# Seven half-size products for the embedding gates of a ten-stage network, with reworked mLSTM inputs, expert loads and output store

**Profiler page.** One profiled execution on the slowest core, in us unless ns is written; L12 is line 12 of the kernel. 1 busy time (PEld: TensorE's weight loads), 2 busy tenths in 40 slices (PEclk: granted clock), 3 DMA queues, 4 the chain that ended last, 5 costly groups with the idle time before them and its releaser, 6 DMA issues. The chain is left out here.

```text
span 5900.4 us, 97463 instructions
## 1 busy us (share of the span) xinstructions
PE 4985.5 (84%) x40401; PEld 2637.2 (45%) x40401; DVE 2376.1 (40%) x3825; ACT 1195.4 (20%) x2176; POOL 627.2 (11%) x481
## 2 busy tenths in 40 slices
PE   7998779868988576996889989999499998967698
PEld 5554323224457432322333479999244443312243
DVE  2345520023126662002634756666643532533341
ACT  1223101012212310101422312222211213411111
POOL 0000100010000040001220000000221332311100
PEclk9999889988989787998899999999799999988899
DMA  4111286662335427675332342332501223667620
GB/s 154 51 51 47 85 302 216 249 243 61 104 102 153 150 86 302 241 276 206 88 96 81 121 98 63 75 70 47 221 29 50 82 89 141 212 234 277 227 84 34
DMA packets 579796, 810.57 MB, mean 137 GB/s; under 512 B 174368, under 2 KB 333600, under 8 KB 578920
## 3 DMA queue, kind: packets, MB, share of 16 engines
q1 hardware_dynamic: 515480, 638.54, 32.8%
q0 software_dynamic: 26240, 95.43, 4.7%
q10 hardware_dynamic: 37712, 71.35, 3.3%
HBM read 1366.67 MB, written 199.82 MB: 265 GB/s over the span
## 5 line engine op out<-in xcount | busy, mean ns | idle before, releaser
L158 PE MATMUL ri_acc<-xT,ri_w 128*128 128x512 f32 (+1 forms) x576 | 254.4, 601 | 12.0 <-DMA ri_w<-in_even_w_in 12.0
L648 PE MATMUL na_acc<-xT,na_w 128*128 128x512 f32 x448 | 215.4, 628 | 14.7 <-ACT na_q L716 7.0
L158 PE MATMUL mi_acc<-xT,mi_w 128*96 128x512 f32 (+1 forms) x512 | 223.3, 596 | 0.0
L4480 PE MATMUL le_gp<-le_g,xT 128*128 128x512 f32 x512 | 220.9, 592 | 0.0
L158 PEld LDWEIGHTS ri_acc<-xT,ri_w 128*128 128x128 f32 (+1 forms) x576 | 109.0, 191 | 157.2 <-issue 145.0
L213 PE MATMUL hi_acc<-hi_T,hi_S 128*128 128x512 f32 x384 | 170.0, 592 | 0.0
L780 DVE SCALAR_TENSOR_TENSOR na_e<-na_s,na_bs 128x256 f32<-128x256 f32 (+1 forms) x96 | 47.1, 491 | 292.1 <-PE na_t L674 253.1
L1757 PE MATMUL moe1e_y_ps<-moe1e_wd,moe1e_hT 128*32 128x512 f32 x1280 | 149.4, 609 | 13.9 <-DMA moe1e_wd<-in_exp_w_down 9.3
L1757 PE MATMUL moe0e_y_ps<-moe0e_wd,moe0e_hT 128*32 128x512 f32 x1280 | 149.0, 608 | 14.0 <-DMA moe0e_wd<-in_exp_w_down 11.9
L1736 PE MATMUL moe0e_u_ps<-moe0w_wu,moe0e_xb 128*32 128x512 f32 x1280 | 144.4, 604 | 18.1 <-DMA moe0w_wu<-in_exp_w_up 9.1
L1840 DVE TENSOR_TENSOR moe0e_hy<-moe0e_hy,moe0e_u_ps 128x512 f32<-128x512 f32 x20 | 13.7, 687 | 352.7 <-ACT moe0e_hy L1806 352.7
(11 more groups left out here) (780 smaller groups left out, 9788.6 us busy)
## 6 DMA issues: line engine op xcount, KB each, us to landing
moe0w_wu<-in_exp_w_up SPq DMA_DIRECT2D x80, 2048.0 KB
xT<-in_exp_w_gate SPq DMA_DIRECT2D x80, 2048.0 KB
x_tm<-in_exp_w_gate SPq DMA_DIRECT2D x80, 2048.0 KB
moe0e_wd<-in_exp_w_down SPq DMA_DIRECT2D x80, 2048.0 KB
moe1w_wu<-in_exp_w_up SPq DMA_DIRECT2D x80, 2048.0 KB
moe1e_wd<-in_exp_w_down SPq DMA_DIRECT2D x80, 2048.0 KB
scratch_rk_f<-ri_out POOLq DMA_DIRECT2D x8, 2048.0 KB, 7.0
sc_rx<-scratch_rk_f SPq DMA_DIRECT2D x32, 512.0 KB, 4.8
```

Of the source, the lines that this page charges most:

```text
L158: mm = pe.matmul(self.acc[i % 2][0:n, h * BANK:(h + 1) * BANK], self.wbuf[i % 3][:, k, 0:n], self.rhs[:, k, h * BANK:(h + 1) * BANK], star ...
L648: mm = pe.matmul(acc[:, h * BANK:(h + 1) * BANK], wt[:, u, :], xT[:, u, h * BANK:(h + 1) * BANK], start=(u == 0), stop=(u == KD - 1))
L4480: mm = pe.matmul(gp[:, n % 2, h * BANK:(h + 1) * BANK], xT[:, k, n * P:(n + 1) * P], g[:, k, h * BANK:(h + 1) * BANK], start=(k == 0), sto ...
```

**Starting point.**

| what | value |
|---|---|
| time, median of 3 runs | 5903.64 us (5903.53 to 5908.01) |
| profiled execution, its own time | 5902.24 us |
| its span, first to last instruction | 5900.4 us |
| mean granted TensorE clock | 0.917 of full speed |
| PE busy | 4985.5 us (84%) |
| DVE busy | 2376.1 us (40%) |
| ACT busy | 1195.4 us (20%) |
| POOL busy | 627.2 us (11%) |

**Computes.**

```python
def layer_embedding(x, p, ple_w, ple_norm, ple_gate):   # twice, at the end of the third and fourth layer
    e = rms_norm(p @ ple_w, ple_norm)                   # (1024 x 256) @ (256 x 1024)
    return x + e * sigmoid(x @ ple_gate)                # (1024 x 1024) @ (1024 x 1024)

def mlstm_mixer(x, w_in, conv_w, conv_b, w_qkv, ...):   # second layer
    xm, z, gates, q_mem = jnp.split(x @ w_in, [768, 1536, 1552], axis=-1)   # 16 gate columns
    xc = silu(conv5(xm) + conv_b)
    q, k = xc_h @ w_qkv[0], xc_h @ w_qkv[1] * 192 ** -0.5     # 4 heads of 192
    v = xm_h @ w_qkv[2]

def moe(x, ...):                                        # first and second layer
    # a router picks 2 of 16 experts for each token; then, in blocks of tokens of one expert
    hb = silu(xb @ w_gate[e]) * (xb @ w_up[e])
    return hb @ w_down[e]
```

**Patch.**

- Layer embeddings: each pair of token tiles goes through seven products of half size (four matmuls each) on sums of blocks, in place of eight. VectorE makes the sums of the gate weights once, GpSimd those of the rows for each pair; ScalarE copies partial products out of PSUM, VectorE adds them. Gate values are handled in pieces of 512 columns. The scheme is the one that the output projections already use (class TokenPairs).
- The output is stored tile by tile from within the last layer embedding, and the copying stage is gone.
- mLSTM inputs: 14 tiles, all 128 wide. The gate columns become 16 matmuls of 32 weight columns by 512 tokens, with four quarters of the columns added up by 8 more. The q, k and v products go by pairs of heads: 128 rows of each head whole, and the remaining 64 of both heads on two halves of TensorE. Results pass through one ring of four PSUM banks and four SBUF buffers. The scaling of k moves from the copies to the weights.
- Experts: the rows of x are stored from the normalization, tile by tile; the first gate weights, the down weights of two streams and, in the first layer, the first up weights are asked for earlier. The load that brings x back stands ahead of the last load of down weights.
- In a delta-rule scan, eight matmuls go by head and then by direction, in place of direction and then head.

The diff, cut:

```diff
...
-    def __init__(self, s, x_tm, xT, w_gate, w_up):
-        self.w_gate, self.w_up = w_gate, w_up
+    def __init__(self, s, x_tm, xT, w_gate, w_up, w_down, first_up=None):
+        self.w_gate, self.w_up, self.w_down = w_gate, w_up, w_down
         KD, F = w_gate.shape[1] // P, w_gate.shape[2]
         in_half = lambda x, b: x[:, b * KD // 2:(b + 1) * KD // 2, :].rearrange("p n (c f) -> p (n c) f", f=F)
         self.wg = [in_half(x, b) for x in (x_tm, xT) for b in range(2)]
-        self.wu = [s.sb(f"wu{b}", [P, KD, F]) for b in range(STREAMS)]
+        self.up_is_there = first_up is not None
+        self.wu = [first_up.got if b == 0 and self.up_is_there else s.sb(f"wu{b}", [P, KD, F]) for b in range(STREAMS)]
...
     def load_gate(self, sp, b, e):
         sp.dma_start(self.wg[b][:], self.w_gate.rearrange("e (k p) f -> e p k f", p=P)[e]).then_inc(self.gate_loaded[b], 16)
 
     def load_up(self, sp, b, e):
         sp.dma_start(self.wu[b][:], self.w_up.rearrange("e (k p) f -> e p k f", p=P)[e]).then_inc(self.up_loaded[b], 16)
+
+    def load_down(self, sp, b, e):
...
+class EarlyUp:
+
+
+    def __init__(self, s, w_up):
+        self.w = w_up.rearrange("e (k p) f -> e p k f", p=P)[0]
+        self.got = s.sb("up", [P, w_up.shape[1] // P, w_up.shape[2]])
+        self.loaded = s.sem("up_loaded")
+
+    def load(self, sp):
+        sp.dma_start(self.got[:], self.w).then_inc(self.loaded, 16)
 
...
         assert lo.shape[2] == 2 * BANK
         KH = self.KH
-        self.S = s.sb("S", [P, 4, KH, P])
+        if room is None:
+            self.S = s.sb("S", [P, 4, KH, P])
+            self.part = s.sb("part", [P, 4, BANK])
+        else:
+            wide = room[:].rearrange("p k f -> p (k f)")
+            self.S = wide[:, 0:4 * KH * P].rearrange("p (j k t) -> p j k t", j=4, k=KH)
+            self.part = wide[:, 4 * KH * P:4 * KH * P + 4 * BANK].rearrange("p (j f) -> p j f", j=4)
...
+                if first_up is not None:
+                    first_up.load(sp)
+                if x_rows is not None:
+                    for n in range(NT):
+                        sp.wait_ge(normed, n + 1)
+                        sp.dma_start(x_rows[n * P:(n + 1) * P], x_tm[:, n, :]).then_inc(rows_stored, 16)
+                    sp.wait_ge(rows_stored, 16 * NT)
...
+                early.load_gate(sp, 0, 0)
+                if not early.up_is_there:
+                    early.load_up(sp, 0, 0)
                 early.load_up(sp, BACKWARD, E - 1)
...
-                early.load_gate(sp, 0, 0)
+                early.load_down(sp, 0, 0)
+                early.load_down(sp, BACKWARD, E - 1)
                 sp.wait_ge(experts_made, 1)
...
-                begin = [0, *inner, E - 1]
-                load(wd, w_down, down_loaded, begin, None)
+                for b, e in enumerate(inner, 1):
+                    sp.dma_start(wd[b][:], w_down.rearrange("e (k p) f -> e p k f", p=P)[e]).then_inc(down_loaded[b], 16)
...
-                next_down(TURNS - 1, None, 0, even)
                 sp.wait_ge(gates, 2 * TURNS)
                 sp.dma_start(x_tm[:], x_rows.rearrange("(n p) d -> p n d", p=P)).then_inc(x_back, 16)
+                next_down(TURNS - 1, None, 0, even)
                 sp.wait_ge(x_back, 16)
 
...
     C, T = qT_out.shape
-    NT = C // QC
+    NT = C // P
...
     w_v = w_in.rearrange("(k p) f -> p k f", p=P)
     G0 = 2 * C
-    M0 = G0 + 4 * HEADS
-    tiles = [w_v[:, :, i * QC:(i + 1) * QC] for i in range(NT)]
-    tiles += [w_v[:, :, C + i * P:C + (i + 1) * P] for i in range(C // P)]
+    M0 = G0 + GATES
...
+    RING = 4
+    extras = {4: [("f", 0, 0, 0), ("f", 0, 0, 1)], 5: [("f", 0, 1, 0), ("f", 0, 1, 1)], 7: [("f", 1, 0, 0), ("f", 1, 0, 1)],
+              8: [("f", 1, 1, 0), ("f", 1, 1, 1)]}
+    by_token = [("t", g, c) for g in range(2) for c in range(NC)]
+    for n, first, last in ((6, 0, 3), (9, 3, 6), (10, 6, 9), (11, 9, 12), (12, 12, 14), (13, 14, 16)):
+        extras[n] = by_token[first:last]
+    order = [u for n in range(N) for u in extras.get(n, [])]
+    ring = ExtraUnits(order, RING)
...
+        ep = s.ps("ep", [P, RING, BANK])
+        lp, quarters = ep[:, 0:2, :], po[:, 0, :]
+        gp = ep[:, 2, 0:NC * GATES].rearrange("p (n f) -> p n f", n=NC)
...
+                def gate_logits():
+                    pe.wait_ge(wg_loaded, 16)
+                    pe.wait_ge(zeros, 1)
+                    for hf in range(T // BANK):
+                        half = slice(hf * BANK, (hf + 1) * BANK)
+                        for k in range(KD):
+                            part = slice(k % 4 * QUARTER, (k % 4 + 1) * QUARTER)
+                            mm = pe.matmul(lp[part, hf, :], wgate[:, k, :], xT[:, k, half], start=(k < 4), stop=(k >= KD - 4))
+                        mm.then_inc(halves, 1)
+
+                def gate_rows():
+                    pe.wait_ge(pick_made, 3)
+                    for n in range(NC):
+                        pe.wait_ge(halves_kept, n * P // BANK + 1)
+                        mm = pe.matmul(gp[:, n, :], quarters[:, n * P:(n + 1) * P], pick[:], start=True, stop=True)
+                    mm.then_inc(gates, 1)
+
...
+                def by_feature(u):
+                    _, pair, which, half = u
+                    k = ring.first[u]
+                    a, b, both = (ep[:, (k + j) % RING, :] for j in range(3))
+                    x = xc[:, 3 * pair:3 * pair + 3, half * BANK:(half + 1) * BANK]
+                    even, odd = wf[:, which, 2 * pair, :], wf[:, which, 2 * pair + 1, :]
+                    rest = wp[:, which, pair, :]
+                    pe.wait_ge(silu, 3 * pair + 3)
+                    free(k)
+                    pe.matmul(a, even[:, 0:P], x[:, 0, :], start=True, stop=False)
+                    free(k + 1)
+                    pe.matmul(b, odd[:, 0:P], x[:, 2, :], start=True, stop=False)
+                    pe.matmul(a, rest[low, 0:P], x[low, 1, :], start=False, stop=True)
+                    pe.matmul(b, rest[high, 0:P], x[high, 1, :], start=False, stop=True).then_inc(extra, 1)
+                    free(k + 2)
+                    pe.matmul(both[low], even[:, P:DH], x[:, 0, :], start=True, stop=False)
+                    pe.matmul(both[high], odd[:, P:DH], x[:, 2, :], start=True, stop=False)
+                    pe.matmul(both[low], rest[low, P:DH], x[low, 1, :], start=False, stop=True)
+                    pe.matmul(both[high], rest[high, P:DH], x[high, 1, :], start=False, stop=True).then_inc(extra, 1)
+
+                def by_tokens(u):
+                    _, pair, c = u
+                    k = ring.first[u]
+                    pe.wait_ge(silu, 3 * pair + 3)
+                    tok = slice(c * P, (c + 1) * P)
+                    src = [xc[:, 3 * pair:3 * pair + 3, tok], xm[:, 3 * pair:3 * pair + 3, PAD + c * P:PAD + (c + 1) * P]]
+                    out = [[ep[:, (k + a) % RING, m * DH:(m + 1) * DH] for m in range(2)] for a in range(2)]
+                    for a in range(2):
+                        free(k + a)
+                        for m in range(2):
+                            pe.matmul(out[a][m], src[m][:, 2 * a, :], wf[:, 1 + m, 2 * pair + a, :], start=(m == 0), stop=False,
+                                      skip_group_check=True)
+                    for m in range(2):
+                        for a, r in enumerate((low, high)):
+                            mm = pe.matmul(out[a][m], src[m][r, 1, :], wp[r, 1 + m, pair, :], start=False, stop=True, skip_group_check=True)
+                    mm.then_inc(extra, 1)
+
+                gate_logits()
                 for n in range(N):
                     rows.multiply(pe, n)
...
+                def keep_extra(u):
+                    k = ring.first[u]
+                    feature = u[0] == "f"
+                    width = BANK if feature else 2 * DH
+                    for j in range(3 if feature else 2):
+                        if (k + j) >= RING:
+                            act.wait_ge(stored[(k + j) % RING], ring.stored_before(k + j))
+                        act.wait_ge(extra, ring.groups[u] + (2 if j == 2 else 1))
+                        act.activation(eo[:, (k + j) % RING, 0:width], ep[:, (k + j) % RING, 0:width], ACT.Copy).then_inc(copied, 1)
+
+                for hf in range(T // BANK):
+                    act.wait_ge(halves, hf + 1)
+                    act.activation(quarters[:, hf * BANK:(hf + 1) * BANK], lp[:, hf, :], ACT.Copy).then_inc(halves_kept, 1)
                 act.wait_ge(c_loaded, 32)
                 for n in range(N):
...
-                    for d in range(2):
-                        for h in range(HEADS):
+                    for h in range(HEADS):
+                        for d in range(2):
                             mm = pe.matmul(s_out[d][:, h, :], kts[c][half[d], h, :], vn[half[d], h, :], start=True, stop=True)
                     mm.then_inc(states, 1)
...
         eps = s.sb("eps", [P, 1])
```

(115 more changed lines are left out.)

252 lines of the change are left out of this document (121 added, 131 removed).

**Estimate beforehand.** TensorE's own work was taken to set the end of the stage where the change acts. mLSTM inputs -70, layer embeddings -23, end -9.5 and experts -15 came together to -117 us: 5786 us, between 5752 and 5825.

**Outcome.** Change in run time: -1.5%.

The changed kernel takes 5816.77 us (median of four runs, 5809.97 to 5825.01) against 5905.83 us before: ratio 0.9849, interval 0.9832 to 0.9866, so 89 us less. The forecast was 5786 us, or 117 us less than its base.

The account below looks back on a forecast made before the run.

Parts of the forecast that it names:

- Two column tiles fewer: mLSTM inputs: two column tiles fewer are 64 records at 0.429 us each, -27.5 us.
- Gate columns by 32 weight columns at a time: mLSTM inputs: gate columns fall from 27.48 us to 6.5 with the adding up, as 32 weight columns let four run at once, -21.
- q and k in five eighths: mLSTM inputs: half-height and half-width matmuls run together in pairs, leaving five of eight, 55.6 to 34.8 us, -20.8.
- k and v by token: mLSTM inputs: k and v products, estimated by columns, 256 records at 0.163 us with six of eight left, -10.4 us.
- Waits of TensorE for the ring of four buffers: mLSTM inputs: waits for the ring of four buffers may give back 10 us.
- the stage's -70: mLSTM inputs: forecast sum of the savings on tiles and products and the 10 us given back, -70 us.
- Seven products: Layer embeddings: seven eighths of 109.88 us is 96.1, -13.7 each; longer end about +2; both stages -23 us.
- The store by tiles: Kernel end: the final copy holds 13.7 us; the last of eight tiles should need about 4, -9.5 us.
- Waits for expert weights shrink with earlier loads and a freer queue: Experts: waits for weights of 11.9 and 8.0 us shrink, -15 us.
- The scan's order: Delta-rule scan: the new order of its matmuls was counted as nothing.
- The strongest way to the other side: mLSTM inputs: stores behind the four-buffer ring bind; 52 reuses at 4.5 us cost TensorE 234 us, kernel about 6020 us.

**Why the prediction was right, and where it was not.**

The direction, the range and the place of the gain were right: the kernel became 89 us faster (5905.83 to 5816.77 us), where 117 were forecast. The main cause is the mLSTM input stage, where TensorE works without a break and each matmul saved is time saved: its stretch went from 362.6 to 295.6 us, and with this stage alone put back the kernel took 5871.81 us, 55 us more (70 us in the stage's own stretch and the wait ahead of it; the other 15 came back in stages that were not edited, about 6 of them in the mLSTM scan and in the projections ahead of the delta-rule scan, which are longer in each of the six profiles with the new input stage, the rest in stages that vary from run to run).

- *Two column tiles fewer, -27.5 us.* Right: 64 records fewer at 0.429 us, with no wait left behind.
- *Gate columns by 32 weight columns at a time, -21 us.* Right: 27.48 us became 5.12 + 1.85, so -20.5. What the forecast did not see is the clock: the old gate columns ran at a granted clock of 0.50 throughout, the new ones at a mean of 0.70, and the first tile behind them fell from 15.65 to 14.00 us as well. How much of the gain is fewer records and how much is the clock stays open.
- *q and k in five eighths, -20.8 us.* The mechanism was right, the size too large. Half-size matmuls do run together, 0.01 us apart, but a pair's records follow each other by about 0.5 us, not 0.43: two units take 9.87 us in place of 13.73, -15.4 in all. With the same matmuls ordered so that no two of one half-size shape were neighbours, the kernel took 5842.17 us, 25 us more, and a unit 8.1 us in place of 4.9, where the same work took 6.9 before; the whole gain of this part is the pairing. The Trainium skill, "TensorE: Matmul & The Clock Gate", Part 3, says that matmuls at different tile positions overlap, while matmuls start and end in strict program order. The second of a pair of one shape starts and ends 0.01 us behind the first here, which agrees with both; but a 64*64 matmul and a 128*64 one behind it, on different halves of the output, started 1.00 us apart, so a different position alone did not make them overlap.
- *k and v by token, -10.4 us.* Too large: three token units took 7.80 us before and 6.94 after, so 16 of them give -4.6.
- *Waits of TensorE for the ring of four buffers, +10 us.* They did not come; the stretch has no idle time. That the stage's -70 came out so closely is luck: these 10 us were not paid, and the two terms above gave 11 less than forecast. The stretch itself became 67.1 us shorter; another 2.85 us are the wait ahead of it (10.67 to 7.82), which the forecast did not count.
- *Seven products, -13.7 us in each layer embedding, and a longer end, +2.* The products went from 109.88 to 96.18 us. In the last stage the end grew by 2.7 us (3.6 to 6.3). In the first one, transpositions wait 2.90 and 1.53 us for the pieces of x, and the way from the first gate product to the next stage's first product shrank by 8.6 us (128.45 to 119.81). Together that is 19.6 us. With eight products put back in both, the kernel took 5833.58 us, 17 us more, and the two stages were 21 us longer, where 23 were forecast.
- *The store by tiles, -9.5 us.* Right: 13.7 us behind the last addition became 5.2, -8.5.
- *Waits for expert weights shrink with earlier loads and a freer queue, -15 us.* This is the step that failed. It took 11.9 and 8.0 us of waiting, summed over whole stages, for waits that the new loads can reach. The largest, 9.28 us, stands before the last down weights, whose load waits until the results have freed its buffer; the load of x that was moved ahead of it changed nothing (9.59 us after). At the second layer's start a wait fell from 7.59 to 5.78 us; the waits for down weights, summed, are 12.3 and 9.8 us where they were 11.9 and 9.3. With the old loads, store and return of x, the kernel took 5814.88 us, the same as the changed kernel.
- *The scan's order, nothing.* VectorE's wait for the state fell from 32.4 to 23.7 us. With the old order the kernel took 5824.46 us, against 5817.85 us for the changed one beside it; the intervals overlap, so whether any of the 8.7 us of wait is time gained stays open.

Of the missing 28 us the larger part is thus the 15 of the expert loads; the two stretches from router to the transpositions behind the experts took 593.8 and 589.2 us before and 596.5 and 589.7 after. Some 3 are of the layer embeddings and 1 of the store. The rest is no larger than what unedited stages vary by: the long convolution alone took from 297.5 to 310.2 us over eight profiles.

The strongest way to the other side, stores behind the ring of four buffers that cost TensorE 4.5 us a reuse, did not come: the stretch has no wait of TensorE.

**What to carry to other kernels.**

Where TensorE works without a break, count its records: matmuls left out come off the time one for one (64 records, 27.5 us). Half-size matmuls save time only in pairs of one shape placed next to each other, and not quite by half: a unit took 6.9 us with no pairs in the old form, 4.9 with pairs, and 8.1 in an order that parts them. Read the granted clock beside each row too: one tile of 32 records took 15.65 us at a mean of 0.89 and 14.00 at 1.00. A sum of waits over a stage is no gain in hand: find each wait in the timeline and ask what lets the transfer start; one that starts when its buffer comes free (9.28 us here) is not shortened by asking for other loads earlier. When a scheme shortens the products, look at the chain behind the last one too: it grew from 3.6 to 6.3 us.

**What the runs showed that was not expected.**

- A half-size matmul without a partner is no cheaper than a whole one. In alternation with whole ones each took about 1.05 us, and the whole ones too, where in a row of one shape a whole matmul takes 0.86 us (two records of 0.429). The Trainium skill, "TensorEngine Tiling (Array Packing)", Key Properties, says that a change of tiling mode drains TensorE; the 1.05 us would agree with that, and so would the 1.00 us between neighbours of two shapes on different halves; but no run here separates the change of mode from the other costs of such a matmul.
- Paired half-size matmuls follow each other by 0.48 to 0.53 us a record, not 0.43; why was not tried.
- Whole stages that no edit touches vary between kernels and runs of this program: the long convolution 297.5 to 310.2 us, the delta-rule scan with one and the same order 693.7 to 703.0 us. One difference is steady: the projections ahead of that scan took 330.0 and 330.1 us behind the old mLSTM input stage and 332.9 to 333.6 behind the new one, though their code is the same; why was not tried. A difference under some 8 us of 5800 needs the rows of its own stretch, not the total.
